# A decoder layer's mixer with eight staging buffers for W_in, its scaling on two engines, and a new order of steps in every slot

## The chip, the cores and the metric

One Trainium2 chip, all 8 of its cores, each running the same program on its own prompt sequence and its own 16 sample tokens. Nothing is exchanged between cores. The metric is the device time of the slowest core in microseconds (us); the median of three runs is given, and traces show the slowest core of one profiled execution.

Each core has five engines with queues of their own: TensorE (PE, and PEld for its weight loads), VectorE (DVE), ScalarE (ACT), GpSimd (POOL) and SyncE (SP), which here only issues DMAs. An engine takes its instructions strictly in the order in which they are written; engines wait for one another by semaphores.

## What is computed

One layer of a hybrid decoder. A prompt of 4096 tokens, with 16 learned meta tokens ahead, goes through a mixer (windowed attention beside a pooling mixer) and a convolutional FFN:

```
h = rms_norm(x, g_pre_mix)
z = h @ w_in + b_in                     # q 8x64 | k 2x64 | v 2x64 | u 512
s = q.k * 64**-0.5 - slope*dist         # each token reads itself and the 128 before it
p = exp(s - m); w = p / (sum(p) + exp(sink - m)); attn = w @ v
pool = ((window mean of u over 2/4/8/16 positions) - u) @ w_pool * pool_scale
mix = concat(rms_norm(attn), rms_norm(pool)) @ w_o;  x = x + rms_norm(mix)
up = rms_norm(x) @ w_up                 # 5632 columns
c = conv_b + up[t-2]*conv_w[0] + up[t-1]*conv_w[1] + up[t]*conv_w[2]
x = x + rms_norm((gelu(c[:2816]) * c[2816:]) @ w_down)
```

The 128 sample tokens (16 a core) go through the same layer for one step, with cached keys, values, pooling inputs and up rows. Outputs are both results and the new caches.

## The kernel before

**Stages.** The prompt with its meta tokens is 33 blocks of 128 positions; block 0 holds the sample tokens and the meta tokens. The mixer (`mix_pe`, `mix_act`, `mix_dve`, `mix_pool`, `mix_sp`, one function for each engine) works in a start and 33 slots, one block each, in the order 1 to 12, 0, 13 to 32; slots are counted from 0. Four blocks make a super block of 512 columns. The FFN (`ffn_pe` and so on) then runs over 8 windows of 510 positions: up product, three taps, gelu, product of the halves, down product.

**The order of work is written out by hand.** Within a slot each engine's function calls its steps in a fixed row; what is shared are the semaphores and the eight PSUM banks, which `claim` hands on: whoever writes a bank next waits for the semaphore value at which its last reader is done. A step that is late holds up everything behind it on its engine.

**The start.** SyncE loads token tiles x (`load_x`, four buffers) and the eight row blocks of W_in (`load_win`, four staging buffers `stage`, so that block 4 waits until block 0 has been scaled). ScalarE takes the sum of squares of a tile (`a_sq`), VectorE the mean (`a_mean`), GpSimd the power -1/2 (`a_pow`), VectorE scales the tile to bf16 (`a_scale`), TensorE transposes it (`a_tr`), VectorE evacuates it (`a_evac`, into PT for tile 0, xT after that). `scale_win` multiplies a block of W_in by g_pre_mix in two VectorE instructions (512 and 768 columns, L1308 and L1311). TensorE transposes the taps and the bias of the convolution (`cw_in`, L790) ahead of the first tile, into PSUM bank 5, and VectorE copies them to `cwb`. Then eight product steps (L803, L812) go through W_in block by block into eight banks at once. After them come the rest of the first super block's projections (`project`, `values`), the products of the sample tokens (`z0_mm`), the scores of slot 0 (`qk`, `score`, `exps`), window sums on GpSimd (`sums`, L1571) and tiles 5 to 8.

**A slot p below 29.** TensorE: transposes of P (`pt`, L671), a part of the next super block's projections, half of the product over W_o of slot p-1 (`wo`, L724), the product of P and v (`pv`), the scores of p+1 (`qk`), the sample's step, the pooling product (`pool_mm`), the other half of `wo`, further parts with a tile's transposes (`a_tr`, L609), scores of p+2, and the transposes of mix_in (`e_tr`, L713). VectorE: the evacuation of those (`mixT`, L1231), maxima of scores (`score`, L1177 to L1181), half of P's evacuation (`pt_evac`), `attn`, means, mix_in's attention half (`mix_in_attn`, L1224), the evacuation of the next tile (L1151), `z_out`. In slots 0 and 1 VectorE also scales W_o (`scale_wo`, L1316). `part(3)` is empty in every slot.

SyncE's queue holds, behind a wait for all eight scalings of W_o (L1802), the loads of the cached keys and values, of biases and of the sample's v, and three stores of the sample's new rows, before it goes on with tiles and stores. ScalarE's `g_sq(1, 0)` waits for these (`d_hb`, `d_new`, L980 and L981).

**Late slots and the last.** Slots 29 to 31 have no projections left; four units of the FFN's up product (`up_of`, L500), half a chunk each, stand among their steps, with ScalarE's tap (`tap_of`, L511) and VectorE's two taps (`conv_of`, L529). Both halves of P's transposes use bank 5 there, and the third up unit too. Slot 32 has up units 6 and 7, the gelus and GpSimd's products of the first seven units (`mul_unit`, L546). The FFN goes on at unit 8; ScalarE's first step on unit 8 waits for the product of unit 6.

## Time and profile before

| | |
|---|---|
| median of 3 runs | 1488.82 us (1488.06 to 1490.3) |
| profiled execution | 1490.53 us |
| its span, slowest core | 1489.3 us (other cores 1479.8 to 1484.1) |
| granted TensorE clock, mean of the slowest core | 0.981 |
| TensorE busy | 1378.3 us, 93% |
| VectorE busy | 979.9 us, 66% |
| ScalarE busy | 790.4 us, 53% |
| GpSimd busy | 530.9 us, 36% |
| HBM read and written | 104.92 MB and 37.33 MB |

The busy share of TensorE is an average over stages that differ: a start in which little is ready, slots that fill it nearly, a turn from the mixer to the FFN, and an FFN that fills it. A gain has to be looked for in the idle time of one stage, by what ended it. A row of the timeline gives start and length in us, the engine, the line, the operation, what it writes and reads, how many, and in brackets the idle time of the engine just before with what ended it.

### The profile page before, as it was taken

The numbers are of one execution on the slowest core, as the hardware profiler recorded it, in microseconds if no ns is written. First come the engines' busy times: TensorE is split into PE (matmuls) and PEld (weight loads), VectorE is DVE, ScalarE is ACT, GpSimd is POOL, SyncE is SP. The second block draws the span as 40 slices with busy tenths as digits, with TensorE's granted clock in tenths as the row PEclk, the third lists the DMA queues.
The fourth block names the chain that finished last, engine by engine and source line by source line (L and its number), as shares of the span: only waits on it lengthen the run. The fifth ranks groups of instructions, "written<-read, shape, count | busy, mean of one in ns | idle before, by whom it ended". The sixth has DMA issues, their size and how long they took to land.

```text
span 1489.3 us, 27805 instructions; the slowest of 8 cores (1479.8 to 1489.3 us)
## 1 busy us (share of the span) xinstructions
PE 1378.3 (93%) x8396; PEld 703.1 (47%) x8546; DVE 979.9 (66%) x1935; ACT 790.4 (53%) x1775; POOL 530.9 (36%) x628
## 2 busy tenths in 40 slices
PE   2678999899999879899999999999999999999997
PEld 1344656455555434454454454454454454444453
DVE  3477676787788847548638738828837836846871
ACT  1357676788787645335525526516616625634531
POOL 1344335265457244214314314313313323323321
PEclk9989999999999989999999999999999999999999
DMA  5935344577776679730030130040040031022004
GB/s 161 266 119 148 98 115 100 118 154 147 165 146 117 131 144 171 167 68 15 29 72 15 29 71 15 15 86 15 15 85 15 10 80 25 1 62 40 9 8 65
DMA packets 51088, 123.32 MB, mean 83 GB/s; under 512 B 13969, under 2 KB 23279, under 8 KB 50880
## 3 DMA queue, kind: packets, MB, share of 16 engines
q0 software_dynamic: 21040, 51.75, 22.6%
q1 hardware_dynamic: 29336, 69.66, 15.1%
q8 instruction: 73, 1.20, 0.3%
q14 instruction: 71, 0.58, 0.1%
q10 hardware_dynamic: 568, 0.14, 0.0%
HBM read 104.92 MB, written 37.33 MB: 96 GB/s over the span
## 4 chain that ended last, share of the span: by engine, by line
PE 82%; DVE 7%; issue 5%; ACT 2%; SPq 1%; DMA 1%; POOL 1%; DVEq 0%; ACTq 0%; POOLq 0%
PE ps L500 39%; PE ps L1908 20%; PE ps L619 6%; PE ps L724 6%; PE ps L671 2%; DVE mx L1177 1%; PE ps L653 1%; PE ps L609 1%; PE ps L713 1%; PE ps L812 1%; PE ps L1887 1%; DVE attn_sb L1201 1%; PE ps L689 1%; ACT P L946 1%; PE ps L663 1%
## 5 line engine op out<-in xcount | busy, mean ns | idle before, releaser
L2057 DVE SCALAR_TENSOR_TENSOR act_out<-ps,cwb,act_out 128x510 f32<-128x510 f32 x672 | 461.0, 743 | 160.8 <-ACT act_out L511 158.6
L511 ACT ACTIVATE act_out<-ps,cwb 128x510 f32<-128x510 f32 x352 | 273.6, 777 | 303.6 <-PE ps L500 293.9
L546 POOL TENSOR_TENSOR act_out<-act_out 128x510 bf16<-128x510 f32 x176 | 226.4, 1289 | 422.1 <-ACT act_out L518 422.1
L500 PE MATMUL ps<-xT,W_up 128*128 128x512 bf16 x1503 | 333.6, 381 | 5.9 <-DVE act_out L2057 3.1
L1908 PE MATMUL ps<-W_dn,act_out 128*128 128x512 bf16 (+1 forms) x1384 | 307.4, 379 | 1.3
L500 PEld LDWEIGHTS ps<-xT,W_up 128*128 128x128 bf16 x1536 | 150.5, 98 | 186.1 <-issue 8.6
L1908 PEld LDWEIGHTS ps<-W_dn,act_out 128*128 128x128 bf16 (+1 forms) x1408 | 149.6, 107 | 146.7 <-issue 1.6
L1521 POOL TENSOR_TENSOR stat<-stat,mhalf 128x1 f32<-128x1 f32 (+1 forms) x103 | 68.4, 669 | 210.8 <-DVE stat L409 210.3
L500 PE MATMUL ps<-xT,up_pool 128*128 128x512 bf16 x624 | 138.6, 379 | 0.8
L500 PE MATMUL ps<-xT,W_in 128*128 128x512 bf16 x624 | 138.6, 379 | 0.8
L724 PE MATMUL ps<-W_o,mixT 128*128 128x512 bf16 x512 | 128.2, 392 | 6.8 <-DVE mixT L1231 5.5
L946 ACT ACTIVATE P<-ps,nm 128x256 bf16<-128x256 f32 (+2 forms) x264 | 120.1, 466 | 25.7 <-DVE nm L1181 22.6
L1983 ACT ACTIVATE z<-ps 128x512 f32<-128x512 f32 (+2 forms) x66 | 39.2, 594 | 177.4 <-PE ps L1908 168.5
L518 ACT ACTIVATE act_out<-act_out 128x510 f32<-128x510 f32 x176 | 108.8, 619 | 14.0 <-DVE act_out L2057 13.7
L1571 POOL TENSOR_TENSOR up_pool<-up_pool 128x527 f32<-128x527 f32 (+2 forms) x80 | 97.9, 1224 | 11.6 <-POOL up_pool L1571 2.3
L500 PEld LDWEIGHTS ps<-xT,up_pool 128*128 128x128 bf16 x640 | 62.6, 98 | 75.5
L500 PEld LDWEIGHTS ps<-xT,W_in 128*128 128x128 bf16 x640 | 62.5, 98 | 75.6 <-issue 0.3
L1177 DVE TENSOR_REDUCE mx<-ps 128x2 f32<-128x512 f32 (+2 forms) x132 | 87.0, 659 | 7.1 <-PE ps L663 6.9
L724 PEld LDWEIGHTS ps<-W_o,mixT 128*128 128x128 bf16 x528 | 51.0, 100 | 63.2 <-issue 12.4
L2065 DVE TENSOR_TENSOR ssq_f<-ssq_f 128x1 f32<-128x1 f32 (+2 forms) x33 | 5.1, 156 | 113.9 <-ACT z L1983 113.9
L2156 POOL TENSOR_TENSOR stat<-stat,mhalf 128x1 f32<-128x1 f32 (+2 forms) x33 | 18.1, 548 | 152.4 <-DVE stat L409 152.4
L619 PE MATMUL ps<-act_out,W_in 128*128 128x512 bf16 x271 | 66.0, 386 | 1.1 <-issue 0.2
(217 smaller groups left out, 1581.7 us busy)
## 6 DMA issues: line engine op xcount, KB each, us to landing
act_out<-xp SPq DMA_DIRECT2D x32, 512.0 KB, 5.5
z<-xp POOLq DMA_DIRECT2D x32, 512.0 KB, 6.9
y_prompt<-z SPq DMA_DIRECT2D x32, 512.0 KB, 2.9
x_in<-y_prompt SPq DMA_DIRECT2D x28, 512.0 KB, 4.2
y_prompt<-z POOLq DMA_DIRECT2D x24, 512.0 KB, 5.5
W_up<-w_up POOLq DMA_DIRECT2D x16, 384.0 KB, 6.4
W_dn<-w_down POOLq DMA_DIRECT2D x2, 2816.0 KB, 38.1
W_up<-w_in SPq DMA_DIRECT2D x8, 640.0 KB, 9.9
```

What stands on the lines that cost most here:

```text
L500: ins = pe.matmul(out=bank(t, bk), lhsT=up_weights(t, hv, j, c), rhs=t.x1nT[:, c, :], start=(c == 0), stop=(c == 7))
L511: act.activation(out=cc_of(t, k, hv)[:, 0:WOUT], in_=bank(t, up_bank(k, hv))[:, 2:512], func=AF.Identity, bias=t.cwb[:, ch, 3:4], scale=t. ...
L518: act.activation(out=c, in_=c, func=AF.Gelu_apprx_tanh).then_inc(s.gelu, 1)
L546: pool.tensor_tensor(out=t.a_sb[:, j, 0:WOUT], in0=cc_of(t, k, 0)[:, 0:WOUT], in1=cc_of(t, k, 1)[:, 0:WOUT], op=ALU.mult).then_inc(s.a_mul, 1)
L619: ins = pe.matmul(out=bank(t, bk), lhsT=t.W_in[:, c, c0:c0 + 128], rhs=t.xT[sn % 2][:, c, :], start=(c == 0), stop=(c == 7))
L724: ins = pe.matmul(out=bank(t, bk), lhsT=t.mixT[:, c, :], rhs=t.W_o[:, c, half * 512:(half + 1) * 512], start=(c == 0), stop=(c == 7))
L946: act.activation(out=t.P[half][:, n, k0:256], in_=bank(t, QKB[j])[:, i * 256 + k0:(i + 1) * 256], func=AF.Exp, bias=t.nm[p % 2][:, h:h + 1 ...
L1177: step(dve.tensor_reduce(out=t.mx[p % 2][:, h:h + 2], in_=bank(t, QKB[j]).rearrange("p (i k) -> p i k", i=2)[:, :, k0:256], axis=AX.X, op= ...
L1521: pool.tensor_tensor(out=out, in0=in_, in1=m, op=ALU.pow).then_inc(done, 1)
L1571: ins = pool.tensor_tensor(out=dst[:, lo:528], in0=src[:, lo:528], in1=src[:, lo - sh:528 - sh], op=ALU.add)
L1908: ins = pe.matmul(out=bank(t, bk)[0:M, :], lhsT=t.a_sb[:, j, i * 128:i * 128 + M], rhs=t.W_dn[:, j, half * 512:(half + 1) * 512], start=(j ...
L2057: dve.scalar_tensor_tensor(out=c, in0=bank(t, up_bank(k, hv))[:, i:i + WOUT], scalar=t.cwb[:, hv * NJ + j, i:i + 1], in1=c, op0=ALU.mult, ...
```

## The change

Four things change.

1. W_in has eight staging buffers in place of four, so no load of it waits. `load_wo`, whose buffers lie over them, waits for the scaling of what it overwrites. `raw` moves behind the eighth.
2. VectorE scales columns 0 to 511 of each block of W_in and ScalarE columns 512 to 1279, with a semaphore `win_a` of its own; the product steps wait for both.
3. The taps' transposes stand behind the products, between the projection u1 and the sample's first product, in bank 0.
4. The steps of all slots and of the start stand in another order on TensorE, ScalarE, VectorE and GpSimd, and the up units of slot 32 have the banks 4, 7, 3, 0 in place of 4, 3, 7, 7.

The diff, cut to its core:

```diff
--- before.py
+++ after.py
-        t.stage = [early[:, i * 1280:(i + 1) * 1280] for i in range(4)]
+        t.stage = [early[:, i * 1280:(i + 1) * 1280] for i in range(8)]
...
-LAST_UPB = (4, 3, 7, 7)
+LAST_UPB = (4, 7, 3, 0)
...
-        pe.wait_ge(s.win, 2 * c + 2)
+        pe.wait_ge(s.win, c + 1)
+        pe.wait_ge(s.win_a, c + 1)
...
+    def taps_tr():
+        pe.wait_ge(s.d_cw, 64)
+        wait_bank(claim(TRB, s.cw_sb, 1))
+        for i in range(4):
+            ins = pe.transpose(out=bank(t, TRB)[:, i * 44:(i + 1) * 44], in_=t.cw_in[0:44, i, :], identity=t.ident_f[0:44, 0:44])
+        ins.then_inc(s.row_tr, 1)
...
     project(1, "u1", 1)
+    taps_tr()
     z0_mm(5, 512, 768, 1)
+    values(1, 7)
     project(1, "u0", 6)
-    values(1, 7)
+    values(2, 2)
+    values(3, 1)
+    qk(0, 1)
+    z0_mm(7, 768, 1280, 2)
+    values(4, 2)
     a_tr(5)
-    qk(0, 1)
-    values(2, 2)
-    z0_mm(7, 768, 1280, 2)
+    qk(1, 0)
     a_tr(6)
-    values(3, 1)
-    values(4, 2)
     a_tr(7)
     a_tr(8)
...
         elif p < NSLOT - 1:
             if p == LATE:
                 pe.wait_ge(s.a_xT, 37)
+            pt(p, 0)
             up_of(0)
-            pt(p, 0)
             pt(p, 1)
             wo(p - 1, 0)
+            pv(p)
             sample(p)
-            pv(p)
+            wo(p - 1, 1)
             qk(p + 1, 1)
             pool_mm(p)
-            wo(p - 1, 1)
             up_of(1)
             up_of(2)
             up_of(3)
+            e_tr(p)
             if p + 2 < NSLOT:
                 qk(p + 2, 0)
...
         else:
-            up_of(0)
             pt(p, 0)
             pt(p, 1)
+            pv(p)
+            up_of(0)
             up_of(1)
-            pv(p)
+            up_of(2)
+            pool_mm(p)
             wo(p - 1, 0)
-            pool_mm(p)
             wo(p - 1, 1)
-            up_of(2)
+            up_of(3)
             e_tr(p)
             wo(p, 0)
-            up_of(3)
             wo(p, 1)
 
 
...
+    def scale_win(c):
+        act.wait_ge(s.d_win[c], 16)
+        act.activation(out=t.W_in[:, c, 512:1280], in_=t.stage[c][:, 512:1280], func=AF.Copy, scale=t.fm[:, 10 + c:11 + c]).then_inc(s.win_a, 1)
...
-    exps(0, 0, (0, 1))
     evacuate(1, "q2")
     evacuate(1, "q3")
+    evacuate(1, "u1")
     a_sq(5)
-    evacuate(1, "u1")
     a_sq(6)
+    exps(0, 0, (0, 1))
+    a_sq(7)
+    exps(0, 1, (0, 1))
+    a_sq(8)
+    sink_exp(0)
+    a_sq(9)
     evacuate(1, "u0")
-    exps(0, 1, (0, 1))
-    a_sq(7)
-    sink_exp(0)
-    a_sq(8)
-    a_sq(9)
...
+            if p > 0:
+                mixT(p - 1)
+            score(p + 1, 0, 0)
             if p == 1:
                 scale_wo(4)
                 scale_wo(5)
+            score(p + 1, 0, 1)
             if p == 1:
                 scale_wo(6)
                 scale_wo(7)
-            if p > 0:
-                mixT(p - 1)
-            score(p + 1, 0, 0)
-            score(p + 1, 0, 1)
             pt_evac(p)
+            recip(p)
             if p == 0:
                 diff(1, 1)
                 diff(1, 2)
-            recip(p)
...
+            sample(p)
             score(p + 1, 1, 0)
-            sample(p)
+            part(3)
             score(p + 1, 1, 1)
-            f_mean(p)
             if sn is not None and bi == 3:
                 diff(sn, 1)
+            f_mean(p)
             if p > 0:
                 g_mean(p - 1)
             part(1)
-            if sn is not None and bi == 2:
-                diff(sn, 0)
             if norm_after_slot(p) is not None:
                 a_mean(norm_after_slot(p))
-            mix_in_attn(p)
-            part(3)
-            if norm_of_slot(p) is not None:
-                a_evac(norm_of_slot(p))
-            if p > 0:
-                z_out(p - 1)
-            part(2)
             if p == 0:
                 scale_wo(0)
                 scale_wo(1)
+            if norm_of_slot(p) is not None:
+                a_evac(norm_of_slot(p))
+            mix_in_attn(p)
+            if sn is not None and bi == 2:
+                diff(sn, 0)
+            part(2)
+            if p > 0:
+                z_out(p - 1)
             if p == 0:
         elif p < NSLOT - 1:
-            score(p + 1, 0, 0)
             pt_evac(p)
...
             mixT(p - 1)
+            score(p + 1, 0, 0)
             recip(p)
             score(p + 1, 0, 1)
-            conv_of(0)
-            sample(p)
             if bi == 0:
                 diff(super_of(B), 2)
                 diff(super_of(B), 3)
             attn(p)
+            conv_of(0)
+            sample(p)
             score(p + 1, 1, 0)
             f_mean(p)
...
         else:
+            pt_evac(p)
             mixT(p - 1)
             recip(p)
-            pt_evac(p)
             attn(p)
             f_mean(p)
             conv_of(0)
-            g_mean(p - 1)
+            mix_in_attn(p)
+            mixT(p)
             conv_of(1)
             conv_of(2)
-            mix_in_attn(p)
-            mixT(p)
+            g_mean(p - 1)
+            g_mean(p)
+            conv_of(3)
             z_out(p - 1)
-            conv_of(3)
-            g_mean(p)
             z_out(p)
...
     block0_uhalo()
-    pool.wait_ge(s.cw_sb, 1)
     sums(1, 0)
     a_pow(5)
-    sink_diff(0)
-    den_sum(0)
     a_pow(6)
     sums(1, 1)
+    sink_diff(0)
+    block0_u()
     a_pow(7)
+    den_sum(0)
     sums(1, 2)
+    pool.wait_ge(s.cw_sb, 1)
     a_pow(8)
-    block0_u()
     a_pow(9)
     block0_qk()
...
             mul_unit(pool, t, s, 4)
             f_pow(p)
+            mul_unit(pool, t, s, 5)
             g_pow(p - 1)
-            mul_unit(pool, t, s, 5)
             mul_unit(pool, t, s, 0)
+            mul_unit(pool, t, s, 1)
+            g_pow(p)
             add_x(p - 1)
-            mul_unit(pool, t, s, 1)
             mul_unit(pool, t, s, 2)
-            g_pow(p)
             mul_unit(pool, t, s, 3)
             add_x(p)
             mul_unit(pool, t, s, 6)
...
-        if c >= 4:
-            sp.wait_ge(s.win, 2 * (c - 3))
-        sp.dma_start(out=t.stage[c % 4][:], in_=d.w_in[c * 128:(c + 1) * 128, :]).then_inc(s.d_win[c % 4], 16)
+        sp.dma_start(out=t.stage[c][:], in_=d.w_in[c * 128:(c + 1) * 128, :]).then_inc(s.d_win[c], 16)
 
     def load_wo(c):
-        if c < 5:
-            sp.wait_ge(s.win, min(16, 2 * c + 10))
+        sp.wait_ge(s.win, min(8, (1024 * c + 1023) // 1280 + 1))
+        sp.wait_ge(s.win_a, min(8, (1024 * c + 1023) // 1280 + 1))
         sp.dma_start(out=t.wo_stage[c], in_=d.w_o[c * 128:(c + 1) * 128, :]).then_inc(s.d_wo[c], 16)
```

VectorE's queue in the start, from the first mean (L409 before, L410 after) on; stat and ssq alternate between tiles, L1139 and L1158 scale a tile, L1151 and L1170 evacuate one, L1342 copies the taps. Before:

```order
L409 TENSOR_SCALAR stat0<-ssq0 128x1
L1139 TENSOR_SCALAR act_out<-act_out,stat0 128x1024
L1151 COPY PT0<-ps 128x1024
L409 TENSOR_SCALAR stat1<-ssq1 128x1
L1139 TENSOR_SCALAR act_out<-act_out,stat1 128x1024
L1151 COPY xT1<-ps 128x8x128
L409 TENSOR_SCALAR stat0<-ssq0 128x1
L1139 TENSOR_SCALAR act_out<-act_out,stat0 128x1024
L1342 COPY cwb<-ps 128x4x44
L1151 COPY xT1<-ps 128x8x128
```

After:

```order
L410 TENSOR_SCALAR stat0<-ssq0 128x1
L410 TENSOR_SCALAR stat1<-ssq1 128x1
L1158 TENSOR_SCALAR act_out<-act_out,stat0 128x1024
L1158 TENSOR_SCALAR act_out<-act_out,stat1 128x1024
L1170 COPY PT0<-ps 128x1024
L410 TENSOR_SCALAR stat0<-ssq0 128x1
L1170 COPY xT1<-ps 128x8x128
L1158 TENSOR_SCALAR act_out<-act_out,stat0 128x1024
L410 TENSOR_SCALAR stat1<-ssq1 128x1
L1326 TENSOR_SCALAR W_in<-W_up01,fm 128x512
```

Tile 1's mean stands ahead of tile 0's scale, tile 2's ahead of tile 1's evacuation; the copy of the taps has left the row, and ScalarE has taken the second half of each scaling of W_in.

VectorE's queue at the end of slot 0 and the start of slot 1; L1316 and L1332 scale pieces of W_o, L1231 and L1250 copy mixT, L1177 and L1196 take the maxima of scores. Before:

```order
L1224 TENSOR_SCALAR mix_in0<-attn_sb0,stat2 128x512
L1151 COPY xT1<-ps 128x8x128
L1316 TENSOR_SCALAR W_o<-W_up01,fm 128x1024 x8
L1231 COPY mixT<-ps 128x1024
L1177 TENSOR_REDUCE mx0<-ps 128x2
L1179 TENSOR_SCALAR nm0<-mx0,nsink 128x1
L1181 TENSOR_SCALAR nm0<-mx0,nsink 128x1
L1177 TENSOR_REDUCE mx0<-ps 128x2
L1179 TENSOR_SCALAR nm0<-mx0,nsink 128x1
```

After (one more row of two pieces of W_o stands ahead of these, and one more with the last two behind):

```order
L1170 COPY xT1<-ps 128x8x128
L1243 TENSOR_SCALAR mix_in0<-attn_sb0,stat2 128x512
L1332 TENSOR_SCALAR W_o<-W_up01,fm 128x1024 x2
L1250 COPY mixT<-ps 128x1024
L1196 TENSOR_REDUCE mx0<-ps 128x2
L1198 TENSOR_SCALAR nm0<-mx0,nsink 128x1
L1200 TENSOR_SCALAR nm0<-mx0,nsink 128x1
L1332 TENSOR_SCALAR W_o<-W_up01,fm 128x1024 x2
L1196 TENSOR_REDUCE mx0<-ps 128x2
L1198 TENSOR_SCALAR nm0<-mx0,nsink 128x1
L1200 TENSOR_SCALAR nm0<-mx0,nsink 128x1
```

The tile's evacuation into xT1 has moved ahead of mix_in0, here and in every slot with a tile; mixT no longer stands behind all eight pieces, and the two scores stand between the last of them.

TensorE's queue from slot 28's transposes of mix_in (L713, L714) into slot 29, the first late one; L500 and L501 are an up unit, L671 and L672 the transposes of P. Before:

```order
L713 MATMUL ps<-ident_b,mix_in0 128x128 x8
L500 MATMUL ps<-xT1,W_up01 128x512 x8
L671 MATMUL ps<-ident_b,P0 128x128 x8
L671 MATMUL ps<-ident_b,P1 128x128 x8
L724 MATMUL ps<-W_o,mixT 128x512 x8
```

After:

```order
L714 MATMUL ps<-ident_b,mix_in0 128x128 x8
L672 MATMUL ps<-ident_b,P0 128x128 x8
L501 MATMUL ps<-xT1,W_up01 128x512 x8
L672 MATMUL ps<-ident_b,P1 128x128 x8
L725 MATMUL ps<-W_o,mixT 128x512 x8
```

The first up unit stands between the two halves of P's transposes instead of ahead of both.

## Rows read from the trace of the kernel before

**Rows 1.** The page's head.

```profile
span 1489.3 us, 27805 instructions; the slowest of 8 cores (1479.8 to 1489.3 us)
```

**Rows 2.** Busy us of PE, PEld, DVE, ACT, POOL by stretch; clock, DMA, GB/s.

```profile
126.70:476.00 349.30, 327.95 (x2779) 191.08 (x2825) 266.63 (x716) 266.16 (x813) 172.60 (x247) 0.97 0.59 129
476.00:566.00 90.00, 69.51 (x447) 34.02 (x453) 58.99 (x125) 47.94 (x123) 36.06 (x46) 0.94 0.71 130
566.00:1489.30 923.30, 906.26 (x4608) 436.57 (x4692) 584.42 (x930) 423.59 (x698) 280.96 (x266) 1.00 0.24 47
```

**Rows 3.** Timeline of the start: start, length, engine, line, what, [idle before].

```profile
9.11 28.37 SPq L1754 DMA_DIRECT2D W_up<-w_in  x7
...
16.88 0.62 PE L790 MATMUL ps<-ident_f,up_pool 44*128 44x44 f32 x4 [11.33 <-DMA up_pool<-conv_b]
...
18.58 0.69 DVE L1151 COPY PT<-ps 128x1024 bf16<-128x1024 bf16 x1 [9.91 <-PE ps L609]
...
29.75 0.69 DVE L1151 COPY xT<-ps 128x1024 bf16<-128x1024 bf16 x1 [0.45 <-PE ps L609]
...
34.47 0.40 PE L803 MATMUL ps<-PT,W_in 128*128 128x32 bf16 x9 [1.16 <-DVE xT L1151]
...
48.48 1.67 PE L812 MATMUL ps<-xT,W_in 128*128 128x512 bf16 x7
...
49.18 0.70 ACT L931 ACTIVATE kT<-ps,fm 128x512 bf16<-128x512 f32 x1
```

**Rows 4.** DMAs of 8 to 22 us (KB, us to landing); busy, 20 to 30.

```profile
DMA packets 1446, 4.04 MB, mean 288 GB/s; under 512 B 443, under 2 KB 619, under 8 KB 1446
...
W_up<-w_in SPq DMA_DIRECT2D x3, 640.0 KB, 11.3
...
20.00:30.00 10.00, 3.04 (x24) 2.32 (x24) 5.48 (x11) 1.73 (x4) 1.58 (x4) 1.00 0.11 43
```

**Rows 5.** Timeline between the first products and slot 0.

```profile
66.97 3.99 POOL L1571 TENSOR_TENSOR up_pool<-up_pool 128x527 f32<-128x527 f32 x3
...
67.11 1.47 DVE L1139 TENSOR_SCALAR act_out<-act_out,stat 128x1024 bf16<-128x1024 f32 x1 [2.37 <-POOL stat L1521]
...
80.39 1.81 PE L671 MATMUL ps<-ident_b,P 128*128 128x128 bf16 x16
```

**Rows 6.** Timeline of slots 0 to 2 on VectorE, SyncE, ScalarE and TensorE.

```profile
91.64 5.64 DVE L1316 TENSOR_SCALAR W_o<-W_up,fm 128x1024 bf16<-128x1024 f32 x8
...
97.43 0.89 SPq L1803 DMA_DIRECT2D W_up<-ck  x1
...
98.24 2.79 PE L724 MATMUL ps<-W_o,mixT 128*128 128x512 bf16 x8 [3.14 <-DVE mixT L1231]
...
116.67 0.42 SPq L1816 DMA_DIRECT2D pool_sample<-z  x1
...
120.10 0.60 ACT L985 ACTIVATE z<-ps 128x512 f32<-128x512 f32 x1 [4.21 <-DMA pool_sample<-z]
...
122.02 0.61 PE L609 MATMUL ps<-ident_b,act_out 128*128 128x128 bf16 x8 [3.18 <-ACT W_up L994]
```

**Rows 7.** Timeline of slot 20, VectorE and TensorE.

```profile
372.31 0.48 DVE L1224 TENSOR_SCALAR mix_in<-attn_sb,stat 128x512 bf16<-128x512 f32 x1
...
372.70 0.68 DVE L1151 COPY xT<-ps 128x1024 bf16<-128x1024 bf16 x1
...
373.14 0.61 PE L713 MATMUL ps<-ident_b,mix_in 128*128 128x128 bf16 x8
```

**Rows 8.** Timeline of the late slots and the turn to the FFN.

```profile
496.97 0.61 PE L671 MATMUL ps<-ident_b,P 128*128 128x128 bf16 x8 [1.06 <-DVE PT L1194]
...
546.08 1.01 PE L713 MATMUL ps<-ident_b,mix_in 128*128 128x128 bf16 x8 [7.14 <-DVE mix_in L1224]
...
560.68 1.55 POOL L546 TENSOR_TENSOR act_out<-act_out 128x510 bf16<-128x510 f32 x1
...
565.94 7.24 PE L500 MATMUL ps<-xT,W_up 128*128 128x512 bf16 x25 [3.11 <-DVE act_out L2057]
```

155 lines of the change are left out of this document (82 added, 73 removed).

## The prediction

> **What bounds the kernel now.** I read the page's head first, then the busy time by stage, then the timeline of the start. The profiled execution took 1490.5 us, 1.2 us more than its span [rows 1], and lies 1.7 us above the median of the runs shown, 1488.8. The sum below is made against 1490.5; the forecast is moved down by 1.7.
>
> By stage [rows 2], TensorE is busy 906.26 of the last 923.3 us (the FFN, which the change leaves alone but for its first wait), 327.95 of 349.3 us in the middle slots, and only 69.51 of 90 us in the last slots and the turn to the FFN. Before the first slot, at 80.4 us, it does little. So there is nothing to win from 566 us on, at most 21 us in the middle, up to some 20 us in the late slots, and the rest lies in the start.
>
> The start has three parts [rows 3, 4, 5]. (a) The first transpose of a token tile waited 11.33 us behind the taps' transposes, whose data is the last of a row of small loads; then five tiles went through in single file, tile 0 evacuated at 18.58 and tile 3 at 29.75, so 3.7 us each. The products begin at 34.47. Meanwhile SyncE's loads of W_in stretch over 28.37 us, since stages 4 to 7 wait for a buffer, and the DMA engines stand at 0.11 from 20 to 30 us. (b) The products run to 50.15 (48.48 and 1.67), 15.7 us, gapless. (c) From there to slot 0 (80.39) 30.2 us pass: tile 5 and later tiles wait for a power on GpSimd that stands behind window sums.
>
> **The change, part by part.**
>
> (a) The taps' transposes leave the head of TensorE's queue, so tiles go as their data lands. Tile 1's mean is now ahead of tile 0's scale, and so on: each tile's round over GpSimd lies beside another tile's work. What is late next is data: VectorE's scaling of W_in stage 1 stands ahead of the scale of tile 4. Stage 1 is issued at 9.11; the three stages of that stretch took 11.3 us to land [rows 4], so 20.4. Then follow on VectorE the stage's 512 columns (under 0.7; eight pieces of 1024 columns took 5.64 us [rows 6]; I take 0.5), the scale of tile 4 (0.7), the evacuation of tile 3 (0.69), on TensorE the last transposes (1.0), the last evacuation (0.69), and four handovers of 0.1: 24.4. The products start 10.1 us earlier; I take 10. The later stages (640 KB at the 288 GB/s of [rows 4]) land some 2.3 us apart: the seventh after stage 0 at 20.4 + 6 x 2.3 = 34.2. A product step takes 1.96 (15.7 by 8), so it is wanted at 24.4 + 7 x 1.96 = 38.1. ScalarE's 768 columns cost between 0.70 (its 512-column form, rows 3) and 1.4, against 1.96 a step: hidden. Bounds: 7 us if stages land 3 us apart with the bias table's load among them, 13 if stage 1 lands with tile 3.
>
> (c) After the products the order is new on four engines. ScalarE evacuates q2, q3 and u1 ahead of the first exponentials, so the sample's product no longer waits for a bank; tile 6's power is taken with tile 5's, ahead of the second window sum; the denominator's sum moves behind tile 7's power. Walking VectorE's queue from the products' end (+0): scores 2.4 to 4, taps and z0 to 7.3, means and v1 to 9, scale 5 to 9.8, W_pool 11.3, score 12.4, v2 and z0_u 13.4, second score 14.4, scale 6 15.2, difference and v3 16.6, evacuation 5 17.3, scale 7 18, evacuation 6 18.9, TensorE's transposes and evacuation 7 20.4, scale 8 (its power behind the third sum, 20.2) 21.5, last transposes 22.2. Slot 0 then starts at +22.3 against +30.2: 7.9 us. Bounds 4 and 10. One row speaks against this: scale 5 to 8 now lie more often beside window sums, and there the scale of a tile took 1.47 us [rows 5] against 0.70 for as many columns [rows 6]; four of them doubled take 3 us off the gain, and W_pool's doubled the fourth: the lower bound. By the Trainium skill (GPSIMD Engine Reference, Specifications) GpSimd and VectorE share their SBUF interface and contend when VectorE runs a 2-port mode or has two SBUF inputs; the trace agrees, with these two durations. By that rule at its worst the whole would be 1474.5 us, without it 1471.5.
>
> (d) Slots 0 to 2 give some back. Before, VectorE scaled all eight pieces of W_o in one row (91.64 to 97.28), then copied mixT, and TensorE stood 3.14 us for it. Now mixT comes first, but two scores stand between the last scalings: the eighth ends 0.7 + 2 x 1.1 = 2.9 us later against the slot, 3.4 with the start of the slot 0.5 later. The product over W_o takes its eight pieces in turn, so it ends where it did. But SyncE's queue waits for the eighth: from 97.43 it issues some twenty small transfers, the last (pool_sample) at 116.67; ScalarE's square of slot 1's output waits for that one (120.10, idle 4.21), and TensorE behind it (122.02, idle 3.18) [rows 6]. This chain is all anchored at the eighth scaling, so its lateness comes through whole: +3.0 us. Bounds 0 and 5. The Trainium skill (DMA: Bandwidth & Descriptors, Issuing engines are not separate DMA queues) has the issuing time usually small beside the transfer; here the trace disagrees, 19.7 us of issuing for kilobytes. By the page this term would be nothing and the whole 1468.5.
>
> (e) Middle slots, 3 to 28. TensorE's order is the same, but for the sample's share ahead of the scores in slots 2 to 11. On VectorE the evacuation of the next tile now stands ahead of mix_in. In a slot with two v tiles in one part this matters: mix_in ends at 372.79 and TensorE's transposes of it start 0.35 later, which is no slack; the evacuation (0.68) now comes between [rows 7]. Such slots are one in four, seven in all; of their mix_in-to-transpose distances three were 1 us or so and four at 0.35 to 0.51, so 4 x 0.55 = 2.2; in the third slot of each four the difference moves behind mix_in and pays for it; in the others the distance was 2.0 to 2.6, which covers 0.6. I take +2; bounds -1 and +6. GpSimd's moved sums and halos lie in its idle time.
>
> (f) Late slots 29 to 31. The second half's transposes waited for VectorE's copy of the first, 1.06 us in the row shown, 1.01 and 1.39 in its two neighbours [rows 8]. Now an up product stands between, and the copy is VectorE's first step. But the bank of the first half is also that of the third up unit, whose taps end late, and VectorE works nearly all of these slots, so it sets the pace: I take 1.1 a slot, -3.3. Bounds 0 and -6.
>
> (g) The last slot: TensorE waited 7.14 us for mix_in behind six tap steps (546.08) and 3.11 us for a bank (565.94), the latter because GpSimd's seventh product (unit 6) ended at 562.2 [rows 8]. Now mix_in comes before four of the tap steps, and the output products end about 5 us earlier, but GpSimd holds units 0 to 3 behind two powers and the last loads behind z_out, and the last tap unit stands behind the mean of the last output: a new wait of about 3 us at the first FFN product. GpSimd's seventh product ends about 1.2 us earlier. -1.2, bounds +4 and -4.
>
> Sum: -10.0 - 7.9 + 3.0 + 2.0 - 3.3 - 1.2 = -17.4, so 1473.1 for a profiled execution and 1471.4 as a median; I say 1471.5. TensorE's granted clock (0.97 in the middle, [rows 2]) is taken as it was: a stretch at the lower of its two levels, 1.2 against 2.4 GHz, comes and goes there, and is part of the spread.
>
> **Rivals.**
> R1, the start is bound by data, not by order: loads move at what they moved between 20 and 50 us plus the stalls. For: stages took 11.3 us. Against: the DMA engines idle at 0.11. Then (a) gives 7 and (c) 4: 1478.5.
> R2, nothing is given back: (d) 0, and the late slots give their 6 and 4: 1463 (1471.5 - 3 - 2.7 - 2.8). For: up to 20 us of idle time there. Against: VectorE is nearly full.
> R3, slower: VectorE becomes the bound of the middle slots. It waits in line for TensorE's transposes at each evacuation, with mix_in behind; if that delays the next slot's mixT and scores as well, each of 26 slots loses time. It decides from 0.75 us a slot (19.4 over 26, with the 2 us counted already); at 0.9 the time is 1471.5 - 2 + 23.4 = 1493. Against: distances of 2.0 to 2.6 us in half the slots.
> R4, the change doesn't do what it says at the start: the tiles still go in single file since the squares wait for the means, so (a) gives only the taps' 8 us and (c) nothing: about 1481.
>
> **How the numbers follow.** Forecast 0.55, R1 0.15, R2 0.15, R4 0.09, R3 0.06. The likeliest reaches 1467 to 1476; with R2's and R1's and R4's times the range is 1463 to 1481, which leaves out R3 and some of R4. A measurement of this kernel tells 0.2% (3 us) from no change. Faster 0.93 (all cases but R3, less 0.01 for a start that gives nothing at all), same 0.02 (that and 0.01 of R3), slower 0.05 (the rest of R3).
>
> **What would show it.** In the new profile the first product stands at 24 to 25 us (a); slot 0's first transposes of P at 60 to 65 (c); ScalarE's square of slot 1's output still waits for pool_sample, now about 6 us (d); mix_in's transposes in every fourth slot wait about half a microsecond (e); no wait for PT's copy in the late slots but some for the third up unit's taps (f); a wait of 3 us at the first FFN product (g). The middle stretch between the end of slot 2 and slot 29 should be 0 to 6 us longer than before; if it is 20 longer, R3 holds. A start of the products after 28 us would be R1 or R4; one at 24 with a slot 0 after 66 would say that the walk over VectorE's queue was wrong.

## The result, and the profile after

The changed kernel takes 1477.82 us (median of 4 runs, 1475.98 to 1478.05) against 1489.56 for the kernel before beside it (4 runs): ratio 0.9917, 95% interval 0.99 to 0.9934, so 11.7 us faster. Forecast were 1471.5 us and a gain of 17.4. The time lies in the forecast's range of 1463 to 1481 but outside the 1467 to 1476 of the likeliest case, and one term of the sum, (e), is most to blame.

The head of the page after, which answers [rows 1], and the stretches of its slowest core that answer [rows 2]: busy us of TensorE, weight loads, VectorE, ScalarE and GpSimd, then the granted clock, the DMA share and GB/s.

```profile
span 1474.6 us, 27978 instructions; the slowest of 8 cores (1467.3 to 1474.6 us)
...
106.80:465.20 358.40, 338.29 (x2840) 192.23 (x2841) 270.53 (x726) 270.00 (x828) 169.51 (x252) 0.96 0.56 127
465.20:551.30 86.10, 69.50 (x459) 34.39 (x459) 59.24 (x124) 46.96 (x123) 35.31 (x47) 0.96 0.74 128
551.30:1474.60 923.30, 910.85 (x4692) 436.58 (x4692) 584.80 (x930) 423.57 (x698) 280.68 (x266) 1.00 0.24 48
```

The last row begins behind the first wait of the FFN and is 923.3 us long as before, so nothing changes from there on. The middle is what grew.

The page shows one core, and the slowest core of before was an unlucky one: 1489.3 us, where the median of its cores took 1483.3. To compare like with like, here is where TensorE starts the transposes of mix_in (the end of a slot's attention), as the median over the eight cores of each trace, less the same of the kernel before. Negative is ahead. Each trace is one execution.

```
                     slot 0   slot 1   slot 2  slot 13  slot 28      end
before (us)           91.84   109.36   123.89   277.24   468.32  1483.29
after                -18.21   -20.11   -14.92    -8.88    -7.51   -13.06
forecast             -17.9             -14.9             -12.9     -17.4
```

At slots 0 and 2 the forecast came out to a few tenths. Between slot 2 and slot 28 the kernel lost 7.4 us where 2 were forecast; the rest after that gave 5.5 where 4.5 were forecast.

The start after, which answers [rows 3] (TensorE on the slowest core; start, length, what, idle before):

```profile
24.36 0.40 PE L800 MATMUL ps<-PT,W_in 128*128 128x32 bf16 x9 [1.26 <-DVE W_in L1326]
24.60 3.15 PE L809 MATMUL ps<-xT,W_in 128*128 128x512 bf16 x7
...
27.83 2.85 PE L809 MATMUL ps<-xT,W_in 128*128 128x512 bf16 x7
...
30.74 1.67 PE L809 MATMUL ps<-xT,W_in 128*128 128x512 bf16 x7
...
39.42 1.67 PE L809 MATMUL ps<-xT,W_in 128*128 128x512 bf16 x7
...
62.43 1.84 PE L672 MATMUL ps<-ident_b,P 128*128 128x128 bf16 x13
```

The products begin at 24.36 (forecast 24.4; before 34.47) and end at 41.1 (before 50.15). On this core the first two of the eight steps take some 3 us each instead of 1.7; on the slowest core of before only the first did (34.47 to 37.64). Slot 0 follows 21.3 us later (forecast 22.3; before 30.2). As medians over the cores the products end at 40.02 against 50.15 and slot 0 begins at 61.00 against 80.39: 10.1 and 9.3 us gained, 19.4 together.

Slot 2, which answers [rows 6]: SyncE's issues, ScalarE's square and TensorE behind it.

```profile
82.04 0.87 SPq L1827 DMA_DIRECT2D W_up<-ck  x1
...
93.00 7.10 SPq L1837 DMA_DIRECT2D vn_hb<-z  x8
...
101.24 0.42 SPq L1840 DMA_DIRECT2D pool_sample<-z  x1
...
104.96 0.60 ACT L990 ACTIVATE z<-ps 128x512 f32<-128x512 f32 x1 [7.51 <-DMA pool_sample<-z]
...
106.88 1.01 PE L610 MATMUL ps<-ident_b,act_out 128*128 128x128 bf16 x8 [6.48 <-ACT W_up L999]
```

The chain is the one described, and TensorE's wait went from 3.18 to 6.48 us (forecast about 6).

### The profile page after: what moved, and what is told of

It is laid out like the page before. It is cut to its first block, busy times and chain, and to the rows that moved or that the text cites. A ratio compares the mean times of both kernels' runs of the same rounds, so it can differ in the third digit from the quotient of the medians.

```text
span 1474.6 us, 27978 instructions; the slowest of 8 cores (1467.3 to 1474.6 us)
## 1 busy us (share of the span) xinstructions
PE 1389.2 (94%) x8546; PEld 701.9 (48%) x8546; DVE 973.8 (66%) x1927; ACT 796.4 (54%) x1783; POOL 524.2 (36%) x628
## 4 chain that ended last, share of the span: by engine, by line
PE 84%; DVE 5%; issue 4%; SPq 2%; DMA 2%; ACT 1%; POOL 1%; DVEq 0%; ACTq 0%; POOLq 0%
PE ps L501 40%; PE ps L1932 20%; PE ps L620 7%; PE ps L725 6%; PE ps L672 2%; PE ps L654 1%; PE ps L809 1%; PE ps L714 1%; PE ps L610 1%; PE ps L690 1%; PE ps L1911 1%; DVE mx L1196 1%; PE ps L664 1%; DVE attn_sb L1220 1%; PE ps L1957 1%
## 5 line engine op out<-in xcount | busy, mean ns | idle before, releaser
L501 PE MATMUL ps<-xT,W_up 128*128 128x512 bf16 x1536 | 338.0, 382 | 8.0 <-DVE act_out L2081 4.0
L501 PEld LDWEIGHTS ps<-xT,W_up 128*128 128x128 bf16 x1536 | 150.6, 98 | 190.5 <-issue 14.3
L501 PE MATMUL ps<-xT,up_pool 128*128 128x512 bf16 x640 | 139.4, 379 | 0.0
L501 PE MATMUL ps<-xT,W_in 128*128 128x512 bf16 x640 | 139.4, 379 | 0.0
L1547 POOL TENSOR_TENSOR stat<-stat,mhalf 128x1 f32<-128x1 f32 (+1 forms) x103 | 64.3, 624 | 201.3 <-DVE stat L410 200.8
L501 PEld LDWEIGHTS ps<-xT,up_pool 128*128 128x128 bf16 x640 | 62.6, 98 | 75.5
L501 PEld LDWEIGHTS ps<-xT,W_in 128*128 128x128 bf16 x640 | 62.6, 98 | 75.5 <-issue 0.3
L1196 DVE TENSOR_REDUCE mx<-ps 128x2 f32<-128x512 f32 (+2 forms) x132 | 87.0, 659 | 14.2 <-PE ps L664 13.9
L1597 POOL TENSOR_TENSOR up_pool<-up_pool 128x527 f32<-128x527 f32 (+2 forms) x80 | 92.1, 1152 | 9.3 <-ACT up_pool L936 2.0
L620 PE MATMUL ps<-act_out,W_in 128*128 128x512 bf16 x288 | 72.7, 398 | 0.0
```

The costliest lines, as they stand in the source:

```text
L501: ins = pe.matmul(out=bank(t, bk), lhsT=up_weights(t, hv, j, c), rhs=t.x1nT[:, c, :], start=(c == 0), stop=(c == 7))
L620: ins = pe.matmul(out=bank(t, bk), lhsT=t.W_in[:, c, c0:c0 + 128], rhs=t.xT[sn % 2][:, c, :], start=(c == 0), stop=(c == 7))
L1196: step(dve.tensor_reduce(out=t.mx[p % 2][:, h:h + 2], in_=bank(t, QKB[j]).rearrange("p (i k) -> p i k", i=2)[:, :, k0:256], axis=AX.X, op= ...
L1547: pool.tensor_tensor(out=out, in0=in_, in1=m, op=ALU.pow).then_inc(done, 1)
L1597: ins = pool.tensor_tensor(out=dst[:, lo:528], in0=src[:, lo:528], in1=src[:, lo - sh:528 - sh], op=ALU.add)
```

## The experiments

In each, "before" and "changed" are the two kernels; positions are medians over the cores as in the table above, from one traced execution each. The ratios are from several executions, and the two need not agree to a us.

**1. The change's halves.** `start_only` is before with the change's start (stages, sharing, taps, order ahead of slot 0); `slots_only` is before with its orders of all slots; `mid_before` is changed with slots 0 to 28 as before. Their diffs are pieces of the diff shown ahead. `mid_before` has the old order on all four engines; its part on VectorE, shortened:

```diff
+            if p == 1: scale_wo(4) ... scale_wo(7)
             if p > 0:
                 mixT(p - 1)
             score(p + 1, 0, 0)
-            if p == 1: scale_wo(4), scale_wo(5)
             score(p + 1, 0, 1)
-            if p == 1: scale_wo(6), scale_wo(7)
...
+            mix_in_attn(p)
             if norm_of_slot(p) is not None:
                 a_evac(norm_of_slot(p))
-            mix_in_attn(p)
```

> The kernel before with the change's start alone (eight stages, scaling shared, taps' transposes behind the products, the order ahead of slot 0 on all engines); the orders of all 33 slots as before. By the median of the cores' traces the whole change stands 20.1 us ahead at slot 1, 14.9 at slot 2, 8.9 at slot 13 and 13.1 at the end. Theory A (the middle's loss of 6 to 7 us is made by the new order of the middle slots): the start alone keeps its lead through the middle: 18 to 20 us ahead at slot 1, some 15 from slot 2 to the end, so 13 to 16 us faster than before, more than the whole change. Theory B (the middle's loss comes with the earlier start itself, as low-clock stretches or traffic that fall elsewhere): it loses 6 us in the middle here too and ends 8 to 10 us faster, less than the whole change, since the late slots' gain is missing.

> The kernel before with the change's orders of all slots (middle, late, last) and the old start. Theory A: the middle costs 6 to 7 us, the late slots and the last give 5 to 5.5 back: within 2 us of before. Theory B: the middle costs at most 1 us, so 4 to 5 us faster than before.

> The changed kernel with the orders of slots 0 to 28 as before on all engines; start, late slots and last slot changed. Theory A: 6 to 7 us faster than the changed kernel, so 17 to 19 us faster than before. Theory B: no more than 1.5 us from the changed kernel.

Measured, as ratios to before: `start_only` 0.9883 (0.9862 to 0.9904), `slots_only` 1.0028 (1.0015 to 1.004), `mid_before` 0.9861 (0.9836 to 0.9885).

```
                     slot 0   slot 1   slot 2  slot 13  slot 28      end
start_only           -18.31   -18.21   -18.15   -17.17   -17.61   -18.69
slots_only            -0.22    -1.48    +3.56    +8.04    +9.16    +3.72
mid_before           -17.98   -17.82   -17.07   -15.46   -15.86   -21.13
after                -18.21   -20.11   -14.92    -8.88    -7.51   -13.06
```

Theory A holds in kind: the loss comes with the slots' orders and not with the earlier start. The start alone keeps its 18 us to the end and beats the whole change; the slots' orders alone are slower than before, 9 us behind by slot 28; the old middle takes 8 us off the changed kernel. The two halves add up within 2 us. Its sizes were all too small: `start_only` was to be 13 to 16 us ahead, `slots_only` within 2 us of before, and `mid_before` 6 to 7 us faster than the changed kernel, since the give-back in slot 2 goes with the slots' orders as well.

Not all of the growth goes with them, though. As medians of each core's own slot lengths, slots 6, 8, 10 and 13 together grew by 3.1 us in the changed kernel, and by 2.0 in `mid_before` and 1.5 in `start_only`, which have the old orders there.

**2. Which engine's order.** `dve_mid` and `pool_mid` are changed with VectorE's, or GpSimd's, order of slots 0 to 28 as before. `addx_back` is one edit:

```diff
                 load_up_part((p - 13) // 8, (p - 13) % 8)
+            if p > 0:
+                add_x(p - 1)
...
             if bi == 2:
                 sums(sn, 1)
-            if p > 0:
-                add_x(p - 1)
```

> The changed kernel with VectorE's order of slots 0 to 28 as before; the other engines as changed. Theory A1 (most of what the middle's new order costs is VectorE's: the last scalings of W_o between scores, 5 us at slot 2, and mix_in behind the evacuation, waits of 0.7 to 1.0 us for mix_in in slots 2, 7 and 11): slot 2 stands at -19 to -20 against before and slots 3 to 28 lose 4 to 6 instead of 7.4: 6 to 8 us faster than the changed kernel. Rival A2 (GpSimd's order makes it): slot 2 recovers its 5 us, the rest stays, so 5 us faster at most.

> The changed kernel with GpSimd's order of slots 0 to 28 as before; the other engines as changed. Theory A1: at most 1.5 us faster than the changed kernel. Theory A2 (the adding of x moved behind the window sums delays each store of an output and with it SyncE's queue: in slot 12 VectorE waits 2.28 us for the sample's rows and TensorE 3.52; and in slot 24 mix_in runs beside a window sum and takes 1.92 us instead of 0.48): slot 12 to 13 falls by 1.5 to 3 us, slot 24 by 2, so 3.5 to 5 us faster than the changed kernel.

> The changed kernel with one edit: GpSimd adds x to the output of the last slot ahead of the window sums, the sink's sum and the power, as before. Theory A2: VectorE no longer waits 2.28 us for the sample's rows in slot 12 and TensorE's wait there falls from 3.52 to about 1.8, so 1.5 to 2.5 us faster than the changed kernel; the rest of GpSimd's order is worth little beside it. Rival: the add's wait for VectorE's output now holds up the power and the sum behind it, and the time is the same or up to 2 us more.

Ratios to before 0.9866 (0.9835 to 0.9896), 0.9882 (0.9855 to 0.991), 0.9884 (0.9855 to 0.9914).

```
                     slot 0   slot 1   slot 2  slot 13  slot 28      end
dve_mid              -18.22   -18.04   -17.31   -15.45   -15.11   -20.34
pool_mid             -17.98   -19.93   -14.58   -11.86   -11.76   -17.48
addx_back            -18.41   -20.30   -14.24   -12.81   -10.75   -15.19
```

VectorE's order is worth 7.3 us of the 8.1 that the whole middle costs, GpSimd's 4.4, so they overlap. A1 had the size of the first but not its place (slot 2 stands at -17.3, not at -19 to -20), and A2 the size of the second. GpSimd's places are two, and both show in the trace. The first is slot 12 of the changed kernel (SyncE, VectorE, then TensorE, one core; then the same copy in `addx_back`):

```profile
234.01 0.58 DVE L1317 SCALAR_TENSOR_TENSOR o_hb<-vn_hb,Pm,ps 64x64 f32<-64x64 f32 x2
...
237.70 5.34 SPq L1846 DMA_DIRECT2D W_up<-o_hb  x8
...
247.12 0.41 DVE L1226 COPY attn_sb<-W_up 16x512 f32<-16x512 f32 x1 [2.28 <-DMA W_up<-o_hb]
...
250.61 0.59 PE L654 MATMUL ps<-B,ident_b 128*128 128x512 bf16 x1 [3.52 <-ACT P L951]
```

```profile
243.56 0.41 DVE L1226 COPY attn_sb<-W_up 16x512 f32<-16x512 f32 x1
...
247.56 0.38 PE L654 MATMUL ps<-B,ident_b 128*128 128x512 bf16 x1 [1.85 <-ACT P L951]
```

SyncE issues the sample's eight rows behind a store of an output, which waits for GpSimd's adding of x; in the changed kernel it began only at 237.70, where VectorE had the rows ready at 234.6. With `add_x` ahead of the sums VectorE's wait is gone on seven of the eight cores, as A2 said, and on the core shown TensorE's falls to 1.85. A2 priced the edit at 1.5 to 2.5 us: the trace has 2.1, the ratios 4.9. The second place is slot 24, VectorE, GpSimd and TensorE of the changed kernel:

```profile
409.94 1.92 DVE L1243 TENSOR_SCALAR mix_in<-attn_sb,stat 128x512 bf16<-128x512 f32 x1
...
410.49 1.08 POOL L1597 TENSOR_TENSOR up_pool<-up_pool 128x527 f32<-128x527 f32 x1
...
412.23 0.77 PE L714 MATMUL ps<-ident_b,mix_in 128*128 128x128 bf16 x8 [1.84 <-DVE mix_in L1243]
```

```profile
410.99 0.48 DVE L1243 TENSOR_SCALAR mix_in<-attn_sb,stat 128x512 bf16<-128x512 f32 x1
```

The second fence is `pool_mid`: 0.48 us for the same instruction. Beside a DMA issue and a window sum of GpSimd it took 1.92 (1.86 to 1.93 on the eight cores), and TensorE stood for it; the slot went from 12.05 to 14.12 us and in `pool_mid` took 12.38. It takes the right moment: in `slots_only`, with the same orders, six of the eight cores took 0.48. By the Trainium skill (GPSIMD Engine Reference, Specifications) the two engines share their SBUF interfaces and contend when the VectorE instruction is in a 2-port mode or has two SBUF inputs. The trace agrees that the VectorE instruction was held up beside GpSimd's; it reads one tile, and in which mode it ran no run here shows.

**3. The give-back in slot 2.** `small_first` moves SyncE's small transfers ahead of its wait for the eighth scaled piece:

```diff
+    sp.dma_start(out=t.sbias[:], ...)
+    for h in range(8): sp.dma_start(out=t.sink_hb[...], ...)
+    sp.wait_ge(s.z0, 2)
+    for h in range(8): sp.dma_start(out=t.vn_hb[...], ...)
+    (the stores to k_sample, v_sample, pool_sample)
     sp.wait_ge(s.wo_ready, 8)
     sp.dma_start(out=t.Kc[:], ...)
...
-    (the same loads and stores)
```

> The changed kernel, but SyncE issues the sixteen small loads of sinks and biases, the eight vn_hb loads and the three stores of the sample's row ahead of its wait for the eighth scaled piece of W_o, where its queue stands idle from 60 to 80 us. Theory C (the 5 us given back between slot 1 and slot 2 are SyncE's issuing of small transfers behind that wait, ended by pool_sample's landing): ScalarE's square of slot 1's output no longer waits for pool_sample, TensorE's wait of 6.5 us in slot 2 is gone, slot 2 stands at -19 to -20 against before, and the time falls by 4 to 6 us against the changed kernel. Rival D (the wait is one of several that end together: the W_o product, the sample's cache loads, z_out's chain): slot 2 gains less than 2 us.

Ratio 0.9887 (0.9873 to 0.9902). Slot 2 stands at -19.86 instead of -14.92, the end at -17.69 instead of -13.06. The square in this kernel, one core, on ScalarE:

```profile
96.50 0.61 ACT L990 ACTIVATE z<-ps 128x512 f32<-128x512 f32 x1
```

It waits for nothing any more, and neither does TensorE behind it. Theory C holds, D falls. In `start_only`, with the eight scalings in one row, the same square waits 2.71 us, less than the 4.21 of before [rows 6]:

```profile
100.28 0.60 ACT L990 ACTIVATE z<-ps 128x512 f32<-128x512 f32 x1 [2.71 <-DMA pool_sample<-z]
```

So the earlier start did not cause the give-back; the scalings' places did.

**4. Late slots and last slot.** `start_late` is before with the change's start and its slots 29 to 31; `best` adds the new order of the middle on TensorE and ScalarE alone.

> The kernel before with the change's start and its order of slots 29 to 31; the middle slots and the last slot (with its banks) as before. By the positions of the cores' medians the start is worth 17.6, the late slots 5.4 (slots 29 to 31 of the changed kernel against those of before), the last slot -1.1 before the FFN. Parts that add: 22 to 23 us faster than before in the traces, 1 to 1.5 faster than the kernel with the middle alone as before. If the late slots' gain hangs on the last slot's order, 18 to 20.

> The kernel before with the change's start, its slots 29 to 31, and in slots 0 to 28 its order on TensorE and ScalarE alone (the sample's product ahead of the scores, the fourth part moved); VectorE, GpSimd and the last slot as before. Theory E (the two engines' order is worth something by itself: slot 10 took 16.84 us with VectorE's old order beside the new one of the others, 18.40 with all orders old; slot 7 13.02 against 13.60): 1 to 2 us faster than the kernel without it, so 22 to 23.5 us faster than before. Rival: these slots differ by how many low-clock stretches fell into them, and the time is that of the kernel without it, within 1 us.

Ratios 0.9855 (0.9813 to 0.9898) and 0.9854 (0.9829 to 0.9878). In the traces they end at -21.15 and -17.87. `start_late` against `start_only`: from slot 28 to the end the late slots give 3.7 us (-4.8 against -1.1). By each core's own slot lengths slots 29 to 31 are 5.2 us shorter, and 0.8 of that is lost again behind them. `mid_before`, which has the new last slot too, gains 5.3 from slot 28 to the end, so that slot is worth 0.5, where the expectation had it costing 1 us. Theory E falls: the new order of those two engines was no faster in the trace, 3.3 us slower, while by the runs the two are the same; the traced difference arose in slots 6 to 10. `start_late`, `mid_before` and `best` are the fastest kernels of this study, some 21 us faster than before and 9 faster than the changed one by the ratios.

**5. The start, part by part.** `taps_first` puts the taps' transposes (and VectorE's copy) back at the head; `four_stages` loads stages 4 to 7 into the buffers of 0 to 3; `scale_vector` scales all columns on VectorE.

```diff
 taps_first
+    pe.wait_ge(s.d_cw, 64)
+    claim(PTB, s.cw_sb, 1)        # four transposes, ahead of a_tr(0)
...
 four_stages
+        if c >= 4:
+            sp.wait_ge(s.win, c - 3)
+            sp.wait_ge(s.win_a, c - 3)
-        sp.dma_start(out=t.stage[c][:], ...).then_inc(s.d_win[c], 16)
+        sp.dma_start(out=t.stage[c % 4][:], ...).then_inc(s.d_win[c % 4], 16)
...
 scale_vector
-    scale_win(0)                  # ScalarE, and so on to scale_win(7)
...
+        dve.tensor_scalar(out=t.W_in[:, c, 512:1280], ...).then_inc(s.win_a, 1)
```

> The changed kernel with the taps' four transposes at the head of TensorE's queue again, their bank and VectorE's copy of them as before. Theory F (the tiles' single file was the squares, means and scales in turn; the products wait for tile 4's data, which lands at 17.5 us whatever stands at the head): tile 0 is transposed at about 17.5 instead of 10.8, the others follow 1.5 us apart, and the products begin at 26, 1.5 to 2 us later than in the changed kernel. Rival G (the wait for the taps sets the start): the products begin at 30 or later, 6 us or more later.

> The changed kernel with four stage buffers of W_in instead of eight: stages 4 to 7 are issued when both engines have scaled the stage whose buffer they take (about 19.5, 21, 23 and 25 us instead of 13 to 15). Theory H (the loads' rate sets when a stage lands, 2.8 us apart, and the products ask for one each 1.9 us after a start that waits for the tiles): stage 7 lands at 37 instead of 35.5, the products end within 1.5 us of the changed kernel. Rival I (eight buffers carry a good part of the start's 10 us): the products end 3 to 5 us later and so does the kernel.

> The changed kernel with all 1280 columns of each stage of W_in scaled by VectorE. Each stage costs VectorE 0.75 us more; two of them stand ahead of the last evacuation before the products. Theory H: the products begin 1.0 to 1.5 us later and end 0.5 to 1.5 us later, since VectorE sits idle 1.4 to 2.4 us ahead of each later stage. Rival J (the sharing carries the start): 3 us or more.

```
              products begin   slot 0     end   ratio to before
after                  24.02   -18.21  -13.06   0.9917 (0.99 to 0.9934)
taps_first             27.71   -14.98   -9.24   0.9935 (0.9916 to 0.9955)
four_stages            23.85   -18.37  -12.08   0.9915 (0.9887 to 0.9943)
scale_vector           24.06   -17.89  -11.10   0.9925 (0.9902 to 0.9948)
```

The taps' place is worth 3.7 us at the products, between F's 1.5 to 2 and G's 6: tile 0 is transposed at 16.35 (F: about 17.5), but the tiles behind it then come 2.0 to 2.7 us apart, not 1.5, behind a scale or an evacuation of VectorE:

```profile
15.79 0.63 PE L791 MATMUL ps<-ident_f,up_pool 44*128 44x44 f32 x4 [10.15 <-DMA up_pool<-conv_b]
16.35 1.04 PE L610 MATMUL ps<-ident_b,act_out 128*128 128x128 bf16 x8
...
21.06 1.01 PE L610 MATMUL ps<-ident_b,act_out 128*128 128x128 bf16 x8 [1.71 <-DVE act_out L1162]
...
28.26 0.41 PE L805 MATMUL ps<-PT,W_in 128*128 128x32 bf16 x9 [1.26 <-DVE W_in L1330]
```

On core 3 of the changed kernel the first four tiles are transposed at 10.80, 12.76, 15.52 and 18.23, just as far apart, and the fifth at 22.12, as its scale stands behind the scaling of stage 1, whose data came at 20.1. So the taps shift the row of tiles as a whole.

```profile
10.80 1.01 PE L610 MATMUL ps<-ident_b,act_out 128*128 128x128 bf16 x8 [5.15 <-DVE act_out L1158]
12.76 1.01 PE L610 MATMUL ps<-ident_b,act_out 128*128 128x128 bf16 x8 [0.94 <-DVE PT L1170]
```

Eight stages are worth nothing that can be measured, and neither is the sharing: each moves slot 0 by 0.3 us or less. I and J fall; H had the ends right, though `scale_vector` was to begin its products 1.0 to 1.5 us later and did not (0.04). The last stage lands at 33.5 to 35.6 us on the cores of the changed kernel and at 33.2 to 37.5 with four buffers. The two were undone one at a time, never together, so that each covers for the other is not ruled out. The taps' place is the one part of the first 10 us that was shown by itself, and it carries 3.7; the rest should lie in the order of means and scales, which was not run alone.

## Why the prediction was right or wrong

**(a) and (c), the start: right,** with some luck in the 17.9 forecast against the 18.2 of slot 0. As medians over the cores (a) gave 10.1 (forecast 10) and (c) 9.3 (7.9): 19.4 by the beginning of slot 0. Slot 0 itself then took some 1.2 us more, in `start_only` too; a median core stood 4.9 us of it at the lower level, 2.5 before. In (a) the row of steps was right to the end: stage 1 was to land at 20.4 and landed at 20.1 on the core shown, the first product came when forecast. What was wrong there is the weight of the eight stages, since four do as well. In (c) four scales of a tile might have been doubled; one was (1.64 us), on every core.

**(d), the give-back: right.** +3.3 against +3.0 from slot 0 to slot 2; experiment 3 takes away exactly this wait. Slot 1 by itself gained 1.9, since mixT came sooner, and slot 2 lost 5.2: the chain hangs on the eighth scaling, as the prediction said, so the first does not help the second.

**(e), the middle: the step that failed.** +7.4 against +2, outside its bounds of -1 to +6, and its 5.4 us of error more than cover the 4.3 by which the cores' medians miss the sum. The term that was mis-sized is the cost of the new order in slots 3 to 28: four waits of half a us for mix_in were counted, and nothing for GpSimd's moved steps or the clock. Its first half was right. Mix_in behind the evacuation is late in five of the seven slots of that kind (3, 7, 11, 24 and 28). The waits of TensorE in this stretch on core 3, engine and line, what for, us in total, times, longest: first before, where it never waited for VectorE's mix_in (the two largest rows), then after, and below them the one of slot 7:

```profile
PE ps L653 <- ACT P L946: 6.1, 9, 1.8
PE ps L705 <- DVE attn_sb L1201: 5.3, 16, 0.7
```

```profile
PE ps L654 <- ACT P L951: 8.1, 10, 3.5
PE ps L706 <- DVE attn_sb L1220: 5.5, 17, 0.8
PE ps L714 <- DVE mix_in L1243: 4.7, 5, 1.8
```

```profile
178.27 0.48 DVE L1243 TENSOR_SCALAR mix_in<-attn_sb,stat 128x512 bf16<-128x512 f32 x1
...
179.21 1.01 PE L714 MATMUL ps<-ident_b,mix_in 128*128 128x128 bf16 x8 [0.98 <-DVE mix_in L1243]
```

(The expectation above calls the first of these slots 2; it is slot 3.) Measured as lengths of slots, each the median of the cores' own, slots 3, 7, 11 and 28 grew by 0.20, 1.14, 0.49 and 0.34 and slots 16 and 20 by nothing: 2.2 us together, just what was reckoned, though not where, so the agreement is luck in part. In slot 20, which answers [rows 7], mix_in ends 1.15 us ahead of the transposes, and no wait is left:

```profile
370.59 0.69 DVE L1170 COPY act_out<-ps 128x1024 bf16<-128x1024 bf16 x1 [0.93 <-PE ps L610]
371.20 0.48 DVE L1243 TENSOR_SCALAR mix_in<-attn_sb,stat 128x512 bf16<-128x512 f32 x1
...
372.83 0.62 PE L714 MATMUL ps<-ident_b,mix_in 128*128 128x128 bf16 x8
```

What the step left out came on top: slot 24 (+2.07, mix_in beside GpSimd) and slot 12 (+1.36, SyncE's queue), both of experiment 2. "GpSimd's moved sums and halos lie in its idle time" looked at GpSimd's own time, not at what stands behind it in SyncE's queue nor at VectorE's instructions beside it. Slots 21 and 22 gave 1.0 back: in slot 21 a wait for a v tile (0.40) and one for the exponentials (0.26) went, and in slot 22 the wait for attn_sb fell from 0.68 to 0.33, as it did in `start_only`.

**The clock was the other thing left out.** The rest of the growth lies in slots 8, 10 and 13 (+0.6, +1.9, +2.1; slot 6 gave 1.5), where the order holds no new wait of that size but the cores stand longer at the lower level (2.7, 3.4 and 4.4 us more as medians; in slot 6 3.4 less). From slot 2 to slot 28 the cores' medians took 345.1 us before and 352.0 after, with 12 and 20 us of it at the lower level. Straight lines through the eight cores of a kernel give 338.7 us plus 0.51 for each us at the lower level before, 339.5 plus 0.47 in `start_only`, 343.2 plus 0.41 after. By this estimate the waits cost some 4 us and the clock some 3 to 4. It is a rough one: no core of the changed kernel had less than 17 us, so its line reaches far beyond its points, and over all traces the price of a us runs from 0.36 to 0.71. `addx_back` shows the clock's part within one program, its core 0 and its core 3 over the same slots (columns as in the stretches above):

```profile
107.49:458.02 350.53, 325.93 (x2771) 188.14 (x2817) 271.26 (x717) 265.56 (x814) 166.47 (x249) 0.98 0.57 129
```

```profile
112.02:455.45 343.43, 322.81 (x2819) 183.71 (x2818) 271.76 (x717) 266.64 (x814) 166.34 (x249) 1.00 0.58 131
```

Core 3 never stood at the lower level there, core 0 for 17 us: 7.1 us apart. Over the whole kernel the two are only 2.2 us apart, since core 3 entered the stretch 4.5 us later. What makes the clock fall in one core and not in its neighbour stays open. The kernels with VectorE's old order have medians of 10 to 14 us of it (before, `start_only`, `mid_before`, `dve_mid`, `start_late`), those with its new order 19 to 24, but `best` (17) and `addx_back` (10) break the rule, and 2.0 of the 3.1 us of slots 6, 8, 10 and 13 are there in `mid_before` too. That the new waits bring the clock down is not shown.

**(f) and (g), late and last: near the sum by luck,** 4.5 forecast. The positions have 5.5, of which `start_only`, without either, shows 1.1; by each core's own lengths it is 5.0. But the parts were off and made up for each other: (f), slots 29 to 31, gave 5.2 (4.2, 0.8 and 0.2) where 3.3 was forecast, and (g), the last slot and what follows, cost 0.2 where 1.2 was to be gained. As [rows 8] is answered, by TensorE in the last slot and at the turn, the slot begins with a wait on the third up unit's taps, the copy of PT is still waited for (1.50 us, 1.76 before), and the FFN's first product waits 3.98 us, where about 3 was forecast and 3.11 was there before:

```profile
512.54 0.61 PE L672 MATMUL ps<-ident_b,P 128*128 128x128 bf16 x8 [1.78 <-DVE act_out L530]
514.65 0.79 PE L672 MATMUL ps<-ident_b,P 128*128 128x128 bf16 x8 [1.50 <-DVE PT L1213]
...
540.25 2.10 PE L501 MATMUL ps<-xT,W_up 128*128 128x512 bf16 x9 [3.37 <-DVE act_out L530]
...
551.30 2.02 PE L501 MATMUL ps<-xT,W_up 128*128 128x512 bf16 x7 [3.98 <-DVE act_out L2081]
```

In slots 29 to 31 the wait for the copy is gone, as forecast, and in slots 30 and 31 the one for the taps is 1.41 and 0.86. In the last slot the forecast had neither.

**The core that was summed.** Every row was read from core 0, which had 20 us at the lower level in the middle already; the slowest cores of the two traces differ by 14.7 us, their medians by 13.1. Reckoned from a median core, the forecast would have had to name the clock as a term.

**The rivals.** R1 (data) fell with `four_stages` and with the start: its 1478.5 us lie nearest to the measured 1477.8, but by coincidence, as it had (a) at 7 and (c) at 4. R2 fell with the 6.48 us wait, R4 with the start. R3 had the right stretch and sign and the wrong mechanism: slots 14 to 20 are as long as before to 0.1 us, and the loss lies in single slots.

## What to carry to other kernels

When an order moves on an engine that is not the bound, follow two more things than its own time: what is queued behind the moved step on the engine that waits for it (here SyncE's queue behind GpSimd's add), and which instructions now run beside it. A start that gets faster keeps its gain only if the first slots' chain is anchored on it; the test is to run the start alone, and here that was better than the whole. And read positions on several cores before pricing a term: a single core's clock was worth 7 us in the middle stretch here, as much as any term but the two of the start.

## What the runs showed of the hardware

- The first of the eight steps of the products took 2.9 to 3.2 us on every core of either kernel, from its start to the next one's, the second 1.7 to 3.0 and the others 1.7, for the same instructions, while the granted clock of the stretch reads 1.00.
- A VectorE tensor_scalar of 512 columns took 0.48 us alone and 1.92 beside a DMA issue (0.79) and a window sum (1.08) of GpSimd. It was seen in slot 24 of the changed kernel on all eight cores, in `pool_mid` on none. In the last slot of both the same instruction took 0.93, beside a product of halves of 1.26.
- Sixteen tiny loads and a few stores on SyncE took 4.86 us (eight sinks) and 7.10 us (eight vn_hb rows) of issuing; moved to where the queue idles they cost nothing that shows, and the kernel ended 4.6 us sooner.
- A us at the lower of TensorE's two levels cost the middle stretch 0.4 to 0.7 us by the slopes of the traces, not all of it, and cores of one program differed by 17 us of it and 7 us of time.
